# A relative bias read back in two halves, and the first conditioning units started on other events

**Trace summary.** One profiled execution on the slowest core, in us unless ns is written; L12 is line 12 of the kernel. 1 busy time (PEld: TensorE's weight loads), 2 busy tenths in 40 slices (PEclk: granted clock), 3 DMA queues, 4 the chain that ended last, 5 costly groups with the idle time before them and its releaser, 6 DMA issues.

```text
span 520.9 us, 8826 instructions; the slowest of 8 cores (512.9 to 520.9 us)
## 1 busy us (share of the span) xinstructions
PE 435.3 (84%) x3715; PEld 261.4 (50%) x3715; DVE 261.4 (50%) x535; ACT 160.2 (31%) x370; POOL 54.4 (10%) x56
## 2 busy tenths in 40 slices
PE   0459889809999999799999999775596969999993
PEld 0228766505767686344444345475532346767530
DVE  0426866069969985556463330217993332423313
ACT  4533225004155332132332340231123343333411
POOL 2010101011012110000110000004770000000000
PEclk9958999958999999979999999989998889999997
DMA  7979999957469499999999999999999999999930
GB/s 203 265 270 282 298 351 316 323 222 252 190 199 346 182 308 332 335 345 344 340 347 331 326 340 340 338 333 344 310 330 343 347 358 324 345 337 347 346 162 20
DMA packets 23278, 155.94 MB, mean 299 GB/s; under 512 B 2726, under 2 KB 2982, under 8 KB 5062
## 3 DMA queue, kind: packets, MB, share of 16 engines
q1 hardware_dynamic: 16144, 113.60, 64.5%
q0 software_dynamic: 5184, 37.75, 21.0%
q10 hardware_dynamic: 1910, 4.02, 3.2%
HBM read 155.08 MB, written 0.28 MB: 298 GB/s over the span
## 4 chain that ended last, share of the span: by engine, by line
PE 70%; DMA 11%; issue 9%; DVE 5%; ACT 3%; POOL 1%; SPq 0%; DVEq 0%; ACTq 0%; POOLq 0%
PE psum L972 16%; PE psum L1177 8%; DMA raw<-w_chunks 5%; PE psum L1226 5%; PE psum L1151 5%; DMA ada_buf<-ada_w 4%; PE psum L1168 4%; PE psum L865 4%; PE psum L1232 4%; PE psum L867 3%; PE psum L866 3%; PE psum L1092 3%; PE psum L1253 2%; DMA x_ctx<-x_win 2%; DVE acc L1333 1%
## 5 line engine op out<-in xcount | busy, mean ns | idle before, releaser
L972 PE MATMUL psum<-raw,h_f 128*98 128x512 f32 x208 | 93.9, 605 | 0.0
L1333 DVE SCALAR_TENSOR_TENSOR acc<-ada_buf,cact,acc 128x512 f32<-128x512 f32 x112 | 85.9, 767 | 6.5 <-DMA ada_buf<-ada_w 2.9
L1583 DVE SCALAR_TENSOR_TENSOR taps<-psum,prm,taps 128x96 f32<-128x96 f32 (+1 forms) x176 | 38.7, 292 | 60.7 <-ACT taps L771 60.7
L972 PEld LDWEIGHTS psum<-raw,h_f 128*98 128x98 f32 x208 | 34.1, 169 | 49.6 <-issue 48.8
L466 POOL DMA_DIRECT2D ada_buf<-ada_w x36 | 19.4, 540 | 223.3 <-DVE acc L1333 171.3
L1177 PE MATMUL psum<-raw,h_f 128*64 128x256 f32 x352 | 40.4, 382 | 0.0
L771 ACT ACTIVATE taps<-psum,prm 128x96 f32<-128x96 f32 (+1 forms) x88 | 29.6, 416 | 30.6 <-PE psum L1124 17.9
L1151 PE MATMUL psum<-raw,h_f 128*32 128x128 f32 x768 | 25.0, 285 | 12.9 <-issue 12.5
L373 POOL TENSOR_TENSOR prod<-u_c,prm 128x1023 f32<-128x1023 f32 x8 | 25.6, 3225 | 91.5 <-DVE u_c L1628 91.5
L865 PE MATMUL psum<-hk_hi,w_hi 128*128 128x512 f32 x64 | 30.4, 474 | 4.9 <-DVE hk_lo L1377 3.7
L1177 PEld LDWEIGHTS psum<-raw,h_f 128*64 128x64 f32 x352 | 24.2, 137 | 13.0 <-issue 1.9
(11 more groups left out here) (167 smaller groups left out, 595.9 us busy)
## 6 DMA issues: line engine op xcount, KB each, us to landing
raw<-w_chunks SPq DMA_DIRECT2D x106, 1024.0 KB, 29.1
ada_buf<-ada_w POOLq DMA_DIRECT2D x36, 1024.0 KB, 12.1
x_ctx<-x_win SPq DMA_DIRECT2D x4, 512.0 KB, 9.6
bias<-rel_scratch ACTq DMA_DIRECT2D x1, 1568.0 KB
xn<-rows ACTq DMA_DIRECT2D x1, 512.0 KB, 10.5
gate<-rows ACTq DMA_DIRECT2D x1, 512.0 KB, 9.7
x<-x_loc ACTq DMA_DIRECT2D x1, 392.0 KB
prm<-params ACTq DMA_DIRECT2D x1, 388.5 KB, 5.1
```

The costliest lines, as they stand in the source:

```text
L972: last = M(psum[0:t, bank], h_f[:, k, 0:t], raw_half(h)[:, cols], start=(k == 0), stop=(k == DK - 1))
L1333: op = V.scalar_tensor_tensor(out=total, in0=place[:, k], scalar=factor, in1=total, op0=ALU.mult, op1=ALU.add)
L1583: op = V.scalar_tensor_tensor(out=tap, in0=psum[:, TR_AT[c % 2], t_in * j + back:t_in * j + back + t], scalar=col("ff", w), in1=tap, op0=A ...
```

**Starting point.**

- time, median of 3 runs: 520.93 us (520.45 to 527.19)
- profiled execution: 522.76 us
- its span on the slowest core: 520.9 us (cores 512.9 to 520.9)
- busy share, PE / DVE / ACT / POOL: 84% / 50% / 31% / 10%
- DMA: 155.94 MB, mean 299 GB/s
- ScalarE's queue (q10): 4.02 MB, 1910 packets
- GpSimd's queue (q0): 37.75 MB
- SyncE's queue (q1): 113.60 MB
- bias read back: one transfer of 1568.0 KB

**Reference program.**

```python
c_act = jax.nn.silu(c)
for layer in range(DEPTH):
    mod = c_act @ ada_w[layer] + ada_b[layer]            # "ada": 1024 x 6144
    sh1, sc1, g1, sh2, sc2, g2 = jnp.split(mod, 6, axis=-1)
    h = rmsnorm(x, norm_g[layer, 0]) * (1.0 + sc1) + sh1
    y = diff_attention(h, ...) if layer == 0 else conformer_conv(h, ...)
    x = x + g1 * y
    ...
# in diff_attention
bias = table[rel_bucket(k_pos[None, :] - q_pos[:, None])].transpose(2, 0, 1)   # 8 heads
logits = jnp.where(mask, logits + bias[:, None], NEG)
p = jax.nn.softmax(logits, axis=-1)
p = p[:, :, 0] - lam_full * p[:, :, 1]                   # lam_full from da_lam ("lambda")
```

**Patch.** The read-back of the bias becomes two transfers of four heads, each with its own semaphore. The first is issued as soon as the scratch is written, ahead of `x_loc` and lambda, in place of a wait for unit 3 of ada; the second is issued after the key mask, ahead of the token mask and the gate biases. The mask addition of a half waits for that half's transfer alone. GpSimd's first unit of ada waits for the first tile of x instead of the second, and its fifth unit (u = 4) no longer waits for the first key weights. `gate_out` no longer waits for the bias.

```diff
--- before.py
+++ after.py
@@ -240,7 +240,8 @@
         psum = ctx.enter_context(nc.psum_tensor("psum", [P, 8, S], F32))
         U_AT, RES_AT, TR_AT, PT_AT, MOD_AT = (0, 1), (2, 3), (4, 5), 6, 7
 
-        consts_in, x_in, xl_in, rel_out, rel_back = (sem(n) for n in ("consts_in", "x_in", "xl_in", "rel_out", "rel_back"))
+        consts_in, x_in, xl_in, rel_out = (sem(n) for n in ("consts_in", "x_in", "xl_in", "rel_out"))
+        rel_back = [sem(f"rel_back{half}") for half in range(2)]
         x_tile_in = [sem(f"x_tile_in{n}") for n in range(QT)]
         w_landed = [sem(f"w_landed{n}") for n in range(2 * SLOTS)]
         ada_landed = [sem(f"ada_landed{n}") for n in range(ADA_PLACES)]
@@ -465,7 +466,7 @@
                     pool.wait_ge(half_used, HALF["q", 1, place_of(u) - 4] + 1)
                 pool.dma_start(place.rearrange("p k n -> p (k n)"), ada_w[u]).then_inc(landed, 16)
 
-            pool.wait_ge(x_tile_in[1], 16)
+            pool.wait_ge(x_tile_in[0], 16)
             def gate_bias(n):
 
                 layer, part, half = ADA_ORDER[n]
@@ -476,8 +477,6 @@
                 G.tensor_tensor(total, total, gate_rows[r:r + 1, S * half:S * (half + 1)], ALU.add).then_inc(acc_ready, 1)
 
             for u in range(2 * SUMMED):
-                if u == 4:
-                    pool.wait_ge(*half_ready(HALF["k", 0, 0]))
                 load_ada(u)
                 if u in (13, 15, 25, 27, 35):
                     gate_bias({13: 4, 15: 5, 25: 10, 27: 11, 35: 16}[u])
@@ -562,8 +561,15 @@
                 k_done(act, 1, 0, m)
                 A.activation(k_t[:, K_SLOT[4 + m]], psum[:, PART_BANK[m % 2]], ACT.Copy).then_inc(k_part, 1)
 
-            _, landed, value = unit(3)
-            act.wait_ge(landed, value)
+            def load_bias(half):
+
+                heads = HEADS // 2
+                act.wait_ge(rel_out, 16)
+                act.dma_start(bias[0:LOCAL, heads * half:heads * (half + 1)],
+                              bass.AP(scratch.tensor, RELS * heads * half, [[1, LOCAL], [RELS, heads], [1, S]]))\
+                   .then_inc(rel_back[half], 16)
+
+            load_bias(0)
             act.dma_start(x[0:LOCAL], x_loc).then_inc(xl_in, 16)
             act.dma_start(lam_t[:].rearrange("p a d -> p (a d)"), lam.partition_broadcast(P)).then_inc(lam_in, 16)
             sum_evacuate(1)
@@ -572,11 +578,9 @@
             for m in range(4):
                 ctx_evacuate(m)
             act.dma_start(maskt[0:LOCAL], key_mask).then_inc(late_in, 16)
+            load_bias(1)
             act.dma_start(tokm[:], tok_mask).then_inc(late_in, 16)
             act.dma_start(gate_rows[0:P:32], gate_b).then_inc(late_in, 16)
-            act.wait_ge(rel_out, 16)
-            act.dma_start(bias[0:LOCAL], bass.AP(scratch.tensor, 0, [[1, LOCAL], [RELS, HEADS], [1, S]]))\
-               .then_inc(rel_back, 16)
             hi(HALF["k", 1, 0])
             act.wait_ge(xl_in, 16)
             A.activation(xn[0:LOCAL], x[0:LOCAL], ACT.Square, accum_out=sm(SS, 1, LOCAL)).then_inc(act_step, own.tick())
@@ -639,7 +643,6 @@
 
                 _, part, half = ADA_ORDER[n]
                 act.wait_ge(mod_mm, n + 1)
-                act.wait_ge(rel_back, 16)
                 if part == G2:
                     act.wait_ge(masked, 2)
                 A.activation(gates[part == G2][0:LOCAL, S * half:S * (half + 1)], psum[0:LOCAL, MOD_AT], ACT.Copy)\
@@ -1404,7 +1407,7 @@
 
             def add_mask(half):
 
-                dve.wait_ge(rel_back, 16)
+                dve.wait_ge(rel_back[half], 16)
                 dve.wait_ge(late_in, 16 * 3)
                 heads = bias[0:LOCAL, 4 * half:4 * half + 4]
                 V.tensor_tensor(heads, heads, maskt[0:LOCAL].unsqueeze(1).broadcast_to([LOCAL, 4, S]), ALU.add)\
```

**Predicted.** The prediction took TensorE's 13.8 us wait for GpSimd's gate bias, behind the late relative bias, as the bound; 521 - 13.8 + 12.3 (later lambda) - 1.5 (earlier units) = 518 us, range 509 to 527.

**After the run.** The edit saved 0.54% of the run time.

The changed kernel takes 518.24 us in the median, the kernel before it 520.68 us, 21 runs each; the ratio is 0.9946, with a 95% interval from 0.9931 to 0.9962. The gain is small and clear of noise.

A forecast was written before the change was run, and what follows sets the result against it.

The forecast's parts named there:

- exchange of waits: ScalarE's queue: TensorE's 13.8 us wait behind the bias is given back, against 12.3 us added by lambda landing later.
- The stall of 13.8 us goes: TensorE at GpSimd's gate bias: the 13.8 us wait behind the late bias and VectorE's mask addition is gone.
- Lambda lands at 70 to 75 us instead of 51.8, and VectorE's next step moves from 63.82 to 76 us: ScalarE's queue: 0.8 MB of bias ahead of lambda delays it, so VectorE's following step slips 12 us.
- TensorE reaches the place of the old stall at 115 us and finds it gone: TensorE at the gate bias: it arrives 12 to 13 us later, at about 115 instead of 116 us, without stalling.
- The queue's total is unchanged, so its last transfer lands at 100 to 108 us: ScalarE's queue at roughly 27 GB/s: gate rows, issued behind the second half of the bias, land at about 100 to 108 us.
- The earlier units bring 1 to 2 us: GpSimd's first conditioning units: they start about 2 us earlier, counted as 1 to 2 us, 1.5 in the sum.

**Why the prediction was right, and which of its terms were not.**

The main cause of the small gain is an exchange of waits within one queue. Before, TensorE stood still for 13.8 us behind the bias transfer, which was last in ScalarE's queue. The change puts half of it first, and behind it the local rows and lambda; lambda had almost no slack (it landed at 51.8 us and was used at 54.37). The stall went to zero, and VectorE waited 12.5 us for lambda instead. That the place in the queue does this is shown by two runs: with the local rows and lambda put ahead again the wait for lambda was gone, but the gate rows, then last in a busy queue, brought back a stall of 15.7 us (520.0 to 521.6 us); with all the small loads put ahead both waits were gone and the kernel took 512.3 to 512.7 us, beside 519.2 and 520.2 us of the change on the same chip.

Two places are named below. The gate product is the product of TensorE that needs GpSimd's gate bias, at which it stood still before. The attention's last product is that of probabilities by values.

Point by point:

- **The stall of 13.8 us goes.** Right: no wait of TensorE for the gate bias is left on any core of the changed kernel.
- **Lambda lands at 70 to 75 us instead of 51.8, and VectorE's next step moves from 63.82 to 76 us.** Right in kind; lambda was used at 68.7 us on the profiled core and at 61.4 to 68.7 us on all, the step ran at 75.80 us.
- **TensorE reaches the place of the old stall at 115 us and finds it gone.** Right: 111.2 us in the median of the cores, 116.1 us on the latest, where it had restarted at 112.8 and 116.5 us.
- **The queue's total is unchanged, so its last transfer lands at 100 to 108 us.** Wrong: on the profiled core the queue was empty by 87 us. The prediction carried the rate of a busy stretch, 27 GB/s, over to one in which GpSimd's queue ran down, because GpSimd was waiting for VectorE to free the places of the units (23.7 us between 30 and 70 us); from 45 to 60 us ScalarE's queue moved 61 GB/s. It did not reach the time, since TensorE came later than that in any case. Where nothing waits early the estimate comes near: with the local rows and lambda first, the mask addition waited for the gate rows until 95.4 to 103.9 us.
- **The earlier units bring 1 to 2 us.** The failed term of the sum. The first unit's sum did start 1.7 us earlier (16.72 against 18.42 us), but lambda, not a unit, then set the pace, and the units made it later: from 28 to 45 us GpSimd's queue moved 3.4 to 3.9 MB on the cores of the change and ScalarE's 0.34 to 0.44 MB, where with the order of the bias alone it was 1.6 to 3.2 and 0.50 to 1.3 MB. There 13 of 24 cores did not wait for lambda at all; in the change every core did. In runs on one chip, the units by themselves are worth 0.75% (ratio 0.9925, 0.9873 to 0.9977) and the order by itself 1.1% (0.9892, 0.9811 to 0.9974); together they were not seen to be worth more than either.
- **What the sum left out.** TensorE no longer comes out of a stall at the lower clock in front of the rest of the attention. On the profiled cores the granted clock from 110 to 120 us was 0.50 before and 1.00 with the change, and products start 0.23 us apart instead of 0.43. The stretch from the gate product to the attention's last product is 67.3 to 67.6 us instead of 69.4 to 70.6, some 2.6 us. The clock dips earlier instead, at 60 to 80 us (0.66 and 0.59), and that is within the arrival at the gate product.

That the sum still came out at 518 us is in part luck. It counted 1.5 us for the exchange of waits and 1.5 us for the earlier units. The exchange gave 1.6 us in the median of the cores (gate product at 112.8 and 111.2 us), but only 0.4 us on the latest core (116.5 and 116.1 us), and the time is that of the slowest core. The units were not seen to add anything, and 2.6 us came from the clock, which the sum did not have. Where the attention's last product begins it is 3.8 us in the median (182.4 to 178.5 us) and 3.0 us on the latest core (186.7 to 183.7). The time shows 2.4 us of it.

What stays open: whether the units cost time beside the new order. The traces say that they make lambda and the gate product later (66.1 and 113.4 us in the median against 60.9 and 110.5 with the order alone, on one chip); the times, two runs of the change (519.2 and 520.2 us) and four of the order alone (518.3 to 520.4 us), are too few and too close to say.

**What to carry to other kernels.**

A transfer that is issued earlier in a shared queue pushes back whatever was ahead of it: here lambda, put behind half of the bias, was used at 68.70 us instead of 54.37. Before moving one, list what stands behind it in that queue, with the time at which each is used and its slack. Count the other queues too: units that started earlier in GpSimd's queue held back ScalarE's. Small loads belong ahead of a large one: here 16 KB of gate rows at the end of a queue brought back a stall as long as that of the bias, 15.7 us. And a wait that is taken away in a stage with full transfers comes back in part: with all the small loads first, 14.5 us won at the gate product were 7.2 us some 80 us later.

**What the hardware showed that was not expected.**

Issuing can hold an engine. With the two halves of the bias, the local rows and lambda in its queue, ScalarE spent 6.86 us on issuing a transfer of 50 KB and 2.23 us on the next, of 16 KB; before, the same two took 0.42 and 0.62 us. ScalarE's timeline of the changed kernel, 38 to 49 us:

```profile
39.15 0.60 ACTq L568 DMA_DIRECT2D bias<-rel_scratch  x1
39.78 6.86 ACTq L582 DMA_DIRECT2D tokm<-tok_mask  x1
46.68 2.23 ACTq L583 DMA_DIRECT2D gate_rows<-gate_b  x1
48.96 1.92 ACT L516 ACTIVATE w_hi<-raw 128x2048 fp32r<-128x2048 f32 x1 [9.41 <-issue]
```

The split of the second key weights ran 1.8 us later for it (48.96 against 47.18 us). On the 16 cores of two profiles of the changed kernel the first of the two took 4.3 to 7.3 us. With the order of the bias alone the same transfers stood ahead of it, but the queue had moved 0.50 to 1.3 MB between 28 and 45 us instead of 0.34 to 0.44, and there it took 0.5 to 2.9 us on 24 cores. So the hold goes with how little of the queue has drained; what it depends on beyond that is not shown. On the profiled core it costs nothing that the trace shows, since VectorE then waits for lambda until 68.70 us.
